# A streaming-encoder layer on one core: four runs of filler products taken out, the last projection's rows turned before their norm, experts ranked by logits, squares in four narrow pieces

## The chip, the cores and the metric

The kernel runs on one core of one Trainium2 chip. The metric is the device time of one execution in microseconds (us). The chip's engines appear under their short names: PE (TensorE, matrix products), ACT (ScalarE), DVE (VectorE), POOL (GpSimd), SP (SyncE, which issues most of the transfers) and the DMA engines that carry them. A q behind a name (PEq, SPq) means the engine's own instruction queue.

## The reference, cut to what matters

One encoder layer is computed for 512 prompt rows and 128 decode rows (8 streams of 16), 640 rows of 1024 in all: five tiles of 128 rows.

```python
# per layer
a = mixer(rmsnorm(x, g_mix))         # n @ w_in, forgetting attention | differential attention, @ w_o
h = x + a
q = rmsnorm(h, g_mem_q) @ w_mq
h = h + mem_attention(q, mk, mv) @ w_mo      # mk, mv = rmsnorm(mem, g_mem_kv) @ w_mk, @ w_mv
h = h + hier_moe(rmsnorm(h, g_ffn))

# in the mixer
diff_o = rmsnorm(diff_o, g_diff) * (1 - lam_init)      # over the 128 values of one head

def rmsnorm(x, g):
    return x * rsqrt(mean(x * x) + EPS) * g

def hier_moe(x):                     # 640 rows
    g_logits = x @ w_group + b_group             # 4 groups
    g_idx = argmax(g_logits); g_p = softmax(g_logits)[g_idx]
    e_logits = (x @ w_erouter + b_erouter)[group g_idx]      # 8 of 32 experts
    top_p, top_i = top_k(softmax(e_logits), 2)
    gate = g_p * top_p / sum(top_p)
    # rows sorted by expert, padded to blocks of 128
    # block: (silu(xb @ w1[e]) * (xb @ w3[e])) @ w2[e], times gate, added to its row
```

The outputs are the two normalized row sets and the new keys, values and forget logits.

## The kernel before

The program is a row of blocks, one behind the other, with a barrier of all engines between two of them. Inside a block every engine's instructions stand in an order written out by hand, and semaphores tie the engines together; no scheduler moves anything. PSUM has 8 banks. Weights and caches come through a ring of six slots of 2 MB, loaded by SP, which waits for the buffer to be free. The blocks and the stretches they fill in the profiled execution:

| block | does | us from the span's start |
|---|---|---|
| n1, pf, fp, fd | first norm, then projection, prompt attention and decode attention of the forgetting heads | 0 to 218 |
| pd, dp, dd | the same three for the differential heads | 218 to 405 |
| ro | `w_o` projection, residual, norm of memory and of h | 405 to 480 |
| memory block | keys, values and queries of the memory attention | 480 to 590 |
| mp, md | memory attention, prompt and decode | 590 to 676 |
| rm | `w_mo` projection, residual, norm, router logits | 676 to 755 |
| MoE | routing, 18 blocks of expert products, combine, last norm | 755 to 1305 |

Projections run as three products in a rounded fp32 form each (`products`, lines 254 to 256): every operand is split into a high part (ACT, `Split.high`, line 208) and a low rest (DVE, `Split.low`, line 213). A block can be given some of that splitting ahead (`ahead`), done inside the decode attention in front of it.

`warm_up` (line 272) is nine fp32 products of the identity with itself, 18 instructions in the trace, whose result nobody reads. It stands first on PE in pd, ro, the memory block and rm (and elsewhere, as in the decode blocks, where it is left alone).

`residual_block` builds ro and rm. PE goes through ten groups, (tile t, half of the columns). DVE adds the residual when a group's products end (`ev`); ACT squares a whole row, takes the root, DVE the inverse, ACT writes the scaled row `xs` (line 1551), PE turns it by eight transposes (`turn`, line 1490) and DVE reads the turned tile out with its gain (`read_out`, line 1574). The turn of row t-1 stands behind the second half of tile t. In rm the router logits of a tile (line 1479, 16 instructions) stand on PE behind the read-out of that tile, in front of the next turn; SP stores the scaled rows for the experts' gather. In ro two tiles of memory rows are turned behind groups 1 and 2, and tile 1's operand split waits behind that work.

`decode_attention` for dd does eight streams b. In step b PE turns cached keys (line 1067), makes scores (1083), the mix of the two softmax parts (1109) and values (1120, 1124); ACT copies keys (line 1194), makes probabilities (line 1202) and copies of turned parts (1246, 1247). Beside that, ACT squares one prompt tile of four heads per step (128x512, line 1207) and the finished streams in three lots, DVE sums the squares by head (line 1305), makes the mean (1311), ACT the root (1215), DVE the inverse (1316) and the normalized rows (1323).

The MoE block's start on DVE is a chain of small operations on 128 x (5 tiles x few) values, each waiting for the one before (`link`): logits plus bias (2055), group (2058 to 2064), softmax of the chosen group's eight expert logits (2066 to 2073), first and second expert (2049 to 2052, 2076 to 2081), the 0/1 matrix M (2085) that PE sums to ranks (1913 to 1918); behind M stand the gates (2087 to 2090). Later the rows are gathered by an indirect DMA, and blocks of 128 rows run up products (1960), a turn (1968) and down products (1977), while weights of 16 expert pairs stream through the ring.

Of the kernel before, what the change touches and what calls it, by code (L numbers as in the profile page):

```python
# [19 lines left out]
ALU = mybir.AluOpType  # L20
# [55 lines left out]
def build(nc, a):  # L76
# [37 lines left out]
    with top:  # L114
# [8 lines left out]
        tri = sb(top, "tri", [P, P])  # L123
        landed = [sem(top, f"landed{i}") for i in range(SLOTS)]
# [379 lines left out]
        def project_block(tag, nT, nH, qX, kX, qS, kS, vN, st, c0, chunk_range, fox, k_out, v_out, lamcol=None,  # L504
# [3 lines left out]
            with ExitStack() as c:  # L508
# [41 lines left out]
                with nc.Block() as block:  # L550
# [40 lines left out]
                    def _(pe):  # L591
                        warm_up(ps[0])
# [369 lines left out]
        def decode_attention(tag, kind, qS, kS, vN, out_to, c0, CT=None, lamcol=None, chunk_range=None, room=None,  # L962
# [14 lines left out]
            with ExitStack() as c:  # L977
# [47 lines left out]
                with nc.Block() as block:  # L1025
# [161 lines left out]
                    def _(act):  # L1187
# [21 lines left out]
                        def square_streams(b0, b1):  # L1209
                            act.wait_ge(ocd, b1)  # L1210
                            square(TP * DH + b0, b1 - b0, ob[:, b0:b1, :])
# [20 lines left out]
                        for b in range(NB):  # L1232
                            if diff and b == TP + 1:
                                roots(1, 0, FIRST)
# [15 lines left out]
                            if diff:  # L1250
                                if b < TP:
                                    square(b * DH, DH, prompt[:, b, :].rearrange("p (h d) -> p h d", h=DH))
                                if b == TP:
                                    square_streams(0, 4)
                                if b == NB - 1:
                                    square_streams(4, NB - 1)
                                if b >= NB - 2:
                                    for x in range(2):
                                        move(2 * (b - NB + 2) + x)
                        if diff:  # L1260
                            square_streams(NB - 1, NB)
# [5 lines left out]
                    def _(dve):  # L1267
# [34 lines left out]
                        def sums(n, i0, i1):  # L1302

                            dve.wait_ge(squared, n)
                            ins = nc.vector.reduce_sum(ss[:, i0:i1], sq[:, i0:i1, :], AX)
                            if i1 in (FIRST, TP * DH + NB):
                                link(ins)

                        def means(i0, i1):
# [3 lines left out]
                        def inverses(i, i0, i1):  # L1313

# [48 lines left out]
                        for b in range(NB):  # L1363
# [17 lines left out]
                            if diff and b == TP + 1:  # L1381
                                inverses(1, 0, FIRST)
# [7 lines left out]
                        if diff:  # L1390
                            sums(TP + 2, FIRST, TP * DH + NB - 1)
                            sums(TP + 3, TP * DH + NB - 1, TP * DH + NB)
                            means(FIRST, TP * DH + NB)
                            inverses(2, FIRST, TP * DH + NB)
# [5 lines left out]
        def residual_block(tag, xT, hN, c0, chunk_range, gain, load=None, mem=None, rows=None,  # L1400
                           router=None, hrows=None, ahead=None, blank=None, next_w=None):
# [9 lines left out]
            with ExitStack() as c:  # L1411
# [5 lines left out]
                rs = sb(c, tag + "rs", [P, nj])  # L1417
# [19 lines left out]
                with nc.Block() as block:  # L1437
# [36 lines left out]
                    def _(pe):  # L1474
# [7 lines left out]
                        def turn(n):  # L1482

                            pe.wait_ge(scaled, n + 1)
                            if n:
                                pe.wait_ge(read, n)
                            if router is not None and n > nm:
                                logits(n - 1 - nm)
                            for k in range(KT):
                                ins = nc.tensor.transpose(ps[6 + k // 4][:, (k % 4) * P:(k % 4 + 1) * P],  # L1490
                                                          xs[:, n % 2, k * P:(k + 1) * P], ident[:, :])
                            ins.then_inc(turned, 1)

                        warm_up(ps[0])
                        for g, (t, half) in enumerate(groups):
# [15 lines left out]
                            if half == 1 and t:  # L1511
# [9 lines left out]
                    def _(act):  # L1521
# [4 lines left out]
                        for n in range(nj):  # L1526
# [19 lines left out]
                            if n >= 2:  # L1546

                                act.wait_ge(turned, n - 1)
                                if rows is not None:
# [862 lines left out]
```

## Time and profile before

| | us |
|---|---|
| time, median of 3 runs | 1303.97 |
| lowest and highest of them | 1303.79, 1307.3 |
| the profiled execution, its own time | 1306.79 |
| its span in the trace | 1305.0 |
| PE busy in the span | 1121.2 (86%) |
| DVE busy | 451.8 (35%) |
| ACT busy | 309.8 (24%) |
| POOL busy | 75.9 (6%) |
| mean granted clock of PE, of full speed | 0.947 |

The three plain runs lie 3.5 us apart; the profiled execution is one more of the same program. The span runs from the first to the last instruction; the 1.8 us between span and time lie around it. Busy times are sums over instructions, and they overlap between engines. A granted clock of 1.00 is 2.4 GHz, 0.50 is 1.2 GHz. In a timeline, the bracket behind a row is the idle time of that engine before it and what ended it.

### The profile page before, as it was taken

To read this page: it belongs to the slowest core of one execution; us is meant where nothing else is said; L and a number is where in the kernel's file an instruction comes from. 1 tells how busy PE (TensorE), PEld (TensorE's weight loads), DVE (VectorE), ACT (ScalarE), POOL (GpSimd) and SP (SyncE) were. 2 spreads that over 40 slices of the span, in tenths; PEclk is the share of its full clock that TensorE was granted. 3 is DMA by queue.
4 is the path that set the end of the run, shared out by engine and by line. 5 is a ranking of instruction groups with operands and counts; after the bars stand their busy time and mean duration, and the time that the engine had idled before them with its cause. 6 is when DMAs were issued, how large, how long until landed. Compare 5 with 4: busy or idle time off the path is not lost. (4 is left out here: it accounts for less than half of the span.)

```text
span 1305.0 us, 16788 instructions
## 1 busy us (share of the span) xinstructions
PE 1121.2 (86%) x6452; PEld 735.2 (56%) x6453; DVE 451.8 (35%) x1038; ACT 309.8 (24%) x679; POOL 75.9 (6%) x109
## 2 busy tenths in 40 slices
PE   5999989998878979998899938999999988877770
PEld 4978557777556867997668834444444433322230
DVE  5432644534865454504563251111111111111106
ACT  7120634302556343304353100000000000000002
POOL 3110002000000000000000000000000000000003
PEclk9999999999988989999999959999999988999895
DMA  8113322235208525414173279999999999999987
GB/s 281 72 54 140 142 75 76 74 105 192 102 12 325 232 66 213 180 65 194 54 286 134 81 293 428 426 429 426 388 426 425 430 428 428 427 429 428 427 341 255
DMA packets 73275, 325.79 MB, mean 250 GB/s; under 512 B 17233, under 2 KB 18018, under 8 KB 60930
## 3 DMA queue, kind: packets, MB, share of 16 engines
q1 hardware_dynamic: 64082, 299.81, 57.2%
q0 software_dynamic: 5104, 13.15, 2.8%
q10 hardware_dynamic: 4032, 12.06, 2.3%
q8 instruction: 38, 0.62, 0.2%
q14 instruction: 19, 0.16, 0.0%
HBM read 294.52 MB, written 35.15 MB: 253 GB/s over the span
## 5 line engine op out<-in xcount | busy, mean ns | idle before, releaser
L1960 PE MATMUL bank<-ring,xT 128*64 128x512 f32 x1152 | 267.4, 622 | 38.9 <-DMA ring<-in_w 37.4
L1960 PEld LDWEIGHTS bank<-ring,xT 128*64 128x64 f32 x1152 | 97.7, 143 | 206.0 <-issue 185.2
L1977 PE MATMUL bank<-ring,hT 128*64 128x512 f32 x576 | 127.6, 594 | 16.2 <-ACT hT L2012 14.1
L2182 DVE TENSOR_TENSOR sg<-bank,sg 128x512 f32<-128x512 f32 x18 | 12.4, 692 | 282.9 <-PE bank L1960 282.9
L1977 PEld LDWEIGHTS bank<-ring,hT 128*64 128x64 f32 x576 | 47.6, 137 | 83.7 <-issue 83.7
L213 DVE TENSOR_TENSOR ring_r<-ring,ring_r 128x512 fp32r<-128x512 f32 x128 | 80.3, 684 | 21.0 <-ACT ring_r L208 20.8
L254 PE MATMUL bank<-ring_r,nH_r 128*128 128x512 f32 x200 | 80.6, 403 | 0.3 <-PE bank L256 0.3
L256 PE MATMUL bank<-ring_r,nT_r 128*128 128x512 f32 x200 | 78.9, 395 | 0.0
L255 PE MATMUL bank<-ring_r,nH_r 128*128 128x512 f32 x200 | 78.8, 394 | 0.0
L208 ACT CAST ring_r<-ring 128x512 fp32r<-128x512 f32 x128 | 70.3, 617 | 35.6 <-PEq L1677 22.8
L2008 ACT ACTIVATE sg<-bank 128x512 f32<-128x512 f32 x18 | 10.8, 597 | 261.5 <-PE bank L1960 261.5
L256 PE MATMUL bank<-ring_r,mixT_r 128*128 128x512 f32 x160 | 63.3, 396 | 0.0
L2187 DVE COPY yb<-bank 128x512 f32<-128x512 f32 x18 | 12.4, 691 | 132.0 <-PE bank L1977 132.0
L2012 ACT COPY hT<-bank 128x512 f32<-128x512 f32 x18 | 10.6, 586 | 177.3 <-PE bank L1968 177.3
L272 PE MATMUL bank<-ident 128*128 128x128 f32 x320 | 44.1, 300 | 6.2 <-PEq L112 3.3
L272 PEld LDWEIGHTS bank<-ident 128*128 128x128 f32 x320 | 42.2, 214 | 8.1 <-issue 8.0
L256 PEld LDWEIGHTS bank<-ring_r,nT_r 128*128 128x128 f32 x200 | 37.5, 188 | 9.3
L254 PEld LDWEIGHTS bank<-ring_r,nH_r 128*128 128x128 f32 x200 | 37.6, 188 | 8.8 <-issue 0.5
L255 PEld LDWEIGHTS bank<-ring_r,nH_r 128*128 128x128 f32 x200 | 37.6, 188 | 8.3
L254 PE MATMUL bank<-qnH_r,ring_r 128*128 128x320 f32 x128 | 39.7, 310 | 0.7 <-PE bank L256 0.7
L255 PE MATMUL bank<-mixT_r,ring_r 128*128 128x320 f32 x128 | 39.5, 309 | 0.0
L256 PE MATMUL bank<-qnH_r,ring_r 128*128 128x320 f32 x128 | 39.5, 309 | 0.0
(400 smaller groups left out, 1784.8 us busy)
## 6 DMA issues: line engine op xcount, KB each, us to landing
ring<-in_w SPq DMA_DIRECT2D x96, 2048.0 KB, 30.9
ring<-in_w_in SPq DMA_DIRECT2D x6, 2048.0 KB, 11.5
expert_rows<-rozero SPq DMA_DIRECT2D x1, 10240.0 KB, 34.8
expert_rows<-yb ACTq DMA_DIRECT2D x18, 512.0 KB, 10.2
ring<-in_cache_mem_k SPq DMA_DIRECT2D x8, 1024.0 KB, 7.2
ring<-in_cache_mem_v SPq DMA_DIRECT2D x8, 1024.0 KB, 8.3
ring<-in_cache_fox_k SPq DMA_DIRECT2D x8, 512.0 KB, 6.4
ring<-in_cache_fox_v SPq DMA_DIRECT2D x8, 512.0 KB, 7.7
```

The costliest lines, as they stand in the source:

```text
L208: nc.scalar.copy(r32(dst), src).then_inc(self.high_done, 1)
L213: nc.vector.tensor_tensor(r32(x), x, r32(high), ALU.subtract).then_inc(self.low_done, 1)
L254: nc.tensor.matmul(out, r32(xh), r32(yh), start=first, stop=False)
L255: nc.tensor.matmul(out, r32(xh), r32(yl), start=False, stop=False)
L256: return nc.tensor.matmul(out, r32(xl), r32(yh), start=False, stop=last)
L272: nc.tensor.matmul(bank[:, 0:P], ident[:, :], ident[:, :], start=True, stop=True)
L1960: ins = nc.tensor.matmul(ps[2 + i][64 * x:64 * x + 64, :], xT[:, k, 64 * x:64 * x + 64], w(2 * i + x, t)[:, k, :], start=k == 0, stop=k == ...
L1977: ins = nc.tensor.matmul(ps[5 + half][64 * x:64 * x + 64, :], hT[:, k, 64 * x:64 * x + 64], w(4 + x, t)[:, k, half * 512:(half + 1) * 512] ...
L2008: nc.scalar.activation(sg[:, :], ps[2][:, :], ACT.Silu).then_inc(silu_done, 1)
L2012: nc.scalar.copy(hT[:, :, :], ps[4][:, :].rearrange("p (k n) -> p k n", k=ET)).then_inc(hT_ready, 1)
L2182: nc.vector.tensor_tensor(hh[:, :], ps[3][:, :], sg[:, :], ALU.mult).then_inc(hid_done, 1)
L2187: nc.vector.tensor_copy(yb[:, 0:512], ps[5][:, :])
```

## The change

1. **Filler products out.** `warm_up` no longer stands in front of ro, rm and the memory block, nor in front of a projection whose operands were split ahead, which is pd.
2. **Narrow squares in dd.** A prompt tile's square becomes four instructions of 128x128, each with an accumulator output that gives the sum of squares of its head; a stream's square follows one step behind its values. The DVE sums are gone; the first root stands at the end of step 4 on ACT (before: at the start of step 5), and the inverse follows directly behind the mean on DVE.
3. **Turn earlier, and unnormalized in rm.** The turn and read-out of row t-1 stand behind the first half of tile t (in ro, tile 1 keeps the second half). In rm PE turns the plain rows `hN`; the factor of each row is kept in `rinv`, so the turn waits for the residual only, and the logits of tile n-1 stand before each turn n.
4. **Routing.** The logits are multiplied by `rinv`, then the bias is added. The second softmax is gone: the first expert is the largest logit, it is masked by -1e30, and the second is the largest of the rest. The gate needs one exponential of a difference; it, the group's softmax sum and the gate products stand behind M. The copy of the triangle matrix goes from DVE to POOL.

```diff
@@ project_block
-                        warm_up(ps[0])
+                        if ahead is None:
+                            warm_up(ps[0])
@@ decode_attention, ACT
-                        def square(i, n, src):
-                            nc.scalar.activation(sq[:, i:i + n, :], src, ACT.Square).then_inc(squared, 1)
+                        def square(i, src):
+                            nc.scalar.activation(sq[:, i, :], src, ACT.Square, accum_out=ss[:, i:i + 1]).then_inc(squared, 1)
...
                                 if b < TP:
-                                    square(b * DH, DH, prompt[:, b, :].rearrange("p (h d) -> p h d", h=DH))
+                                    for h in range(DH):
+                                        square(b * DH + h, prompt[:, b, h * P:(h + 1) * P])
+                                if b:
+                                    square_stream(b - 1)
                                 if b == TP:
-                                    square_streams(0, 4)
+                                    roots(1, 0, FIRST)
@@ decode_attention, DVE
-                            if diff and 0 < b <= TP:
-                                sums(b, (b - 1) * DH, b * DH)
                             if diff and b == TP:
-                                sums(TP + 1, TP * DH, FIRST)
-                                means(0, FIRST)
-                            if diff and b == TP + 1:
-                                inverses(1, 0, FIRST)
+                                means(1, 0, FIRST)
@@ residual_block, PE (DVE's read_out likewise)
-                            pe.wait_ge(scaled, n + 1)
                             if n:
                                 pe.wait_ge(read, n)
-                            if router is not None and n > nm:
-                                logits(n - 1 - nm)
+                            if router is not None and n:
+                                logits(n - 1)
+                            if router is not None:
+                                pe.wait_ge(ev, 2 * n + 2)
+                            else:
+                                pe.wait_ge(scaled, n + 1)
+                            src = xs[:, n % 2, :] if router is None else hN[:, n, :]
-                        warm_up(ps[0])
-                            if half == 1 and t:
+                            if t and half == (1 if t == 1 and nm else 0):
                                 turn(nm + t - 1)
@@ moe_block, DVE
-                        link(v.tensor_copy(trib[:, :], tri[:, :]))
-                        link(v.tensor_tensor(L, LOGITS..., router_bias..., ALU.add))
+                        link(v.tensor_tensor(L, LOGITS..., bc(rinv[:, :], 36), ALU.mult))
+                        link(v.tensor_tensor(L, L, router_bias..., ALU.add))
...
-                        v.tensor_tensor(e8[:, 0], e8[:, 2], bc(s5[:, 4], EPG), ALU.subtract).then_inc(exponents_in, 1)
-                        dve.wait_ge(exponents, 2)
-                        link(v.reduce_sum(s5[:, 5], e8[:, 1], AX))
-                        link(v.reciprocal(s5[:, 5], s5[:, 5]))
-                        link(v.tensor_tensor(e8[:, 3], e8[:, 1], bc(s5[:, 5], EPG), ALU.mult))
-                        link(v.reduce_max(s5[:, 6], e8[:, 3], AX))
-                        first(e8[:, 4], e8[:, 3], s5[:, 6], ...)
+                        first(e8[:, 4], e8[:, 2], s5[:, 4], ...)
```

Where the order moves, at three places. First the end of rm on PE, from the last three products of tile 4's second half on (lines 254 to 256, later 255 to 257: products; 1490 or 1478: a turn; 1479 or 1463: the logits of a tile). Before:

```order
L254 MATMUL bank<-ring_r,rmxH_r 128x512
L255 MATMUL bank<-ring_r,rmxH_r 128x512
L256 MATMUL bank<-ring_r,mixT_r 128x512
L1479 MATMUL bank<-router,mixT 128x36 x8
L1490 MATMUL bank<-ident,rmxs 128x128 x8
L1479 MATMUL bank<-router,mixT 128x36 x8
L1490 MATMUL bank<-ident,rmxs 128x128 x8
L1479 MATMUL bank<-router,mixT 128x36 x8
```

After:

```order
L255 MATMUL bank<-ring_r,rmxH_r 128x512
L256 MATMUL bank<-ring_r,rmxH_r 128x512
L257 MATMUL bank<-ring_r,mixT_r 128x512
L1463 MATMUL bank<-router,mixT 128x36 x8
L1478 MATMUL bank<-ident,hN 128x128 x8
L1463 MATMUL bank<-router,mixT 128x36 x8
```

Behind the last product stand one turn and two logits where two turns and three logits stood; the other turn and logits now stand between the two halves of tile 4, and the turns read `hN` in place of `rmxs`.

Next a step of dd on ACT, b = 1 (`ddsq`: squares, `ddss`: their sums, `ddo`: a stream's values, `nT`: the prompt tile). Before:

```order
L1246 COPY ddan<-bank 32x128
L1247 COPY ddat<-bank 128x256
L1207 ACTIVATE ddsq<-nT 128x512
L1202 ACTIVATE ddp,ddrs<-bank,ddmx 128x272
L1194 COPY nH<-bank 128x2x256
```

After:

```order
L1246 COPY ddan<-bank 32x128
L1247 COPY ddat<-bank 128x256
L1209 ACTIVATE ddsq,ddss<-nT 128x128 x4
L1209 ACTIVATE ddsq,ddss<-ddo 128x128
L1204 ACTIVATE ddp,ddrs<-bank,ddmx 128x272
L1196 COPY nH<-bank 128x2x256
```

Five squares stand in front of the next step's probabilities and keys, where one stood.

Last the routing on DVE, from the chosen group's expert logits to the second expert's first operation (names are the tiles whose room is reused: `xT`, `yb`). Before:

```order
L2066 TENSOR_REDUCE xT<-xT 128x40
L2067 TENSOR_REDUCE yb<-xT 128x5
L2068 TENSOR_TENSOR xT<-xT,yb 128x40
L2070 TENSOR_REDUCE yb<-xT 128x5
L2071 RECIPROCAL yb<-yb 128x5
L2072 TENSOR_TENSOR xT<-xT,yb 128x40
L2073 TENSOR_REDUCE yb<-xT 128x5
L2049 TENSOR_TENSOR xT<-xT,yb 128x40
L2050 TENSOR_TENSOR xT<-xT,route 128x40
L2051 TENSOR_REDUCE yb<-xT 128x5
L2052 TENSOR_TENSOR xT<-xT,yb 128x40
L2076 SCALAR_TENSOR_TENSOR xT<-xT 128x40
```

After:

```order
L2051 TENSOR_REDUCE xT<-xT 128x40
L2052 TENSOR_REDUCE yb<-xT 128x5
L2037 TENSOR_TENSOR xT<-xT,yb 128x40
L2038 TENSOR_TENSOR xT<-xT,route 128x40
L2039 TENSOR_REDUCE yb<-xT 128x5
L2040 TENSOR_TENSOR xT<-xT,yb 128x40
L2055 SCALAR_TENSOR_TENSOR xT<-xT 128x40
```

The five rows of the softmax, L2068 to L2073 and the wait for ACT's exponential among them, are gone, and the ranking of the experts starts directly behind the largest logit.

## Rows read from the trace of the kernel before

**Rows 1.** Timeline around the start of pd: start us, us, engine, line, operation, count.

```profile
218.55 2.25 PE L272 MATMUL bank<-ident 128*128 128x128 f32 x18 [0.30 <-PEq L1025]
219.18 2.50 DVE L213 TENSOR_TENSOR ring_r<-ring,ring_r 128x512 fp32r<-128x512 f32 x4 [1.36 <-ACT ring_r L208]
220.56 0.48 PE L254 MATMUL bank<-ring_r,nH_r 128*128 128x512 f32 x1
```

**Rows 2.** ACT and DVE groups by shape, dp and dd: count, busy us, mean ns.

```profile
L899 ACT ACTIVATE nH<-bank,dpmx 128x128 f32<-128x128 f32 x8 | 2.9, 368 | 2.5 <-DVE dpmx L949 2.4
L899 ACT ACTIVATION_READ_ACCUMULATOR nH<-bank,dpmx 128x1 f32 x32 | 6.3, 197 | 0.0
L1207 ACT ACTIVATE ddsq<-nT 128x512 f32<-128x512 f32 x4 | 2.5, 630 | 0.0
L1305 DVE TENSOR_REDUCE ddss<-ddsq 128x4 f32<-128x512 f32 x5 | 3.3, 679 | 0.0
```

**Rows 3.** ACT's timeline in dd, the copy in the middle of a step.

```profile
374.40 0.26 ACT L1246 COPY ddan<-bank 32x128 f32<-32x128 f32 x1 [1.18 <-PE bank L1109]
```

**Rows 4.** PE's timeline in ro: tile 1's first product, the last turn's wait.

```profile
421.46 0.50 PE L254 MATMUL bank<-ring_r,roxH_r 128*128 128x512 f32 x1 [1.58 <-DVE mixT_r L213]
475.10 1.30 PE L1490 MATMUL bank<-ident,roxs 128*128 128x128 f32 x5 [4.19 <-DVE mixT L1574]
```

**Rows 5.** PE's timeline where the memory block starts.

```profile
480.37 4.18 PE L272 MATMUL bank<-ident 128*128 128x128 f32 x18 [3.33 <-PEq L112]
484.20 0.72 PE L254 MATMUL bank<-ring_r,mqT_r 128*128 128x512 f32 x1
```

**Rows 6.** Stretches: length, PE, PEld, DVE, ACT, POOL busy, granted clock, DMA share, GB/s.

```profile
475.00:480.30 5.30, 1.94 (x8) 1.57 (x8) 1.29 (x2) 0.00 (x0) 0.00 (x0) 0.50 0.00 0
480.40:484.10 3.70, 3.70 (x17) 3.70 (x18) 3.11 (x6) 3.70 (x8) 0.00 (x0) 0.50 0.29 35
676.40:678.50 2.10, 2.06 (x19) 2.09 (x19) 1.44 (x3) 2.09 (x5) 0.00 (x0) 1.00 0.46 40
744.70:755.10 10.40, 8.98 (x40) 8.46 (x40) 1.29 (x2) 0.00 (x0) 0.00 (x0) 0.50 0.13 50
```

**Rows 7.** Timeline of rm: its start, then its end.

```profile
677.06 1.29 DVE L213 TENSOR_TENSOR mixT_r<-mixT,rmxH_r 128x512 fp32r<-128x512 f32 x2 [2.83 <-ACT rmxH_r L208]
678.44 0.48 PE L254 MATMUL bank<-ring_r,rmxH_r 128*128 128x512 f32 x1
740.52 1.87 PE L1479 MATMUL bank<-router,mixT 128*128 128x36 f32 x16
742.23 1.07 PE L1490 MATMUL bank<-ident,rmxs 128*128 128x128 f32 x8
744.73 3.60 PE L1479 MATMUL bank<-router,mixT 128*128 128x36 f32 x16 [1.43 <-ACT rmxs L1551]
750.11 1.29 DVE L1574 TENSOR_TENSOR mixT<-bank,gcol 128x512 f32<-128x512 f32 x2 [5.49 <-PE bank L1490]
751.46 3.62 PE L1479 MATMUL bank<-router,mixT 128*128 128x36 f32 x16 [1.38 <-DVE mixT L1574]
```

**Rows 8.** The chain of waits through the routing: start us, us, what.

```profile
758.67 0.21 DVE xT L2068
...
760.09 0.21 DVE xT L2049
...
763.00 0.34 DVE rM L2085
...
764.93 0.19 DVE yb L2095
```

**Rows 9.** Stretches of the MoE block, columns as in rows 6.

```profile
794.00:930.00 136.00, 130.68 (x630) 55.67 (x630) 18.31 (x28) 8.39 (x13) 7.71 (x13) 1.00 1.01 427
930.00:950.00 20.00, 19.43 (x96) 8.43 (x92) 3.06 (x5) 1.13 (x2) 0.19 (x1) 1.00 0.88 360
1028.00:1229.00 201.00, 164.96 (x720) 63.21 (x717) 21.11 (x34) 7.70 (x13) 7.18 (x12) 0.92 1.01 428
```

More of the change, by code:

```diff
@@ L123, in build @@
         tri = sb(top, "tri", [P, P])
+        rinv = sb(top, "rinv", [P, T])
         landed = [sem(top, f"landed{i}") for i in range(SLOTS)]
@@ L1300, in turned, with means @@
                                 nc.vector.tensor_copy(out_to[p, j, o:o + n * TD].rearrange("p j (b n) -> p j b n", b=n), src[p, x])
[L1302 to L1309, printed above, removed]
+                        def means(i, i0, i1):
+                            dve.wait_ge(squared, i1)
                             nc.vector.tensor_scalar(ss[:, i0:i1], ss[:, i0:i1], 1.0 / W, EPS, ALU.mult, ALU.add).then_inc(mean, 1)
-                        def inverses(i, i0, i1):
                             dve.wait_ge(root, i)
@@ L1390, in _ @@
                         if diff:
[L1391 to L1394, printed above, removed]
+                            means(2, FIRST, TP * DH + NB)
                             normalize(TP + 1)
@@ L1400, in residual_block @@
         def residual_block(tag, xT, hN, c0, chunk_range, gain, load=None, mem=None, rows=None,
-                           router=None, hrows=None, ahead=None, blank=None, next_w=None):
+                           router=None, hrows=None, ahead=None, blank=None, next_w=None, factor=None):
             nm = 2 if mem is not None else 0
@@ L1546, in _ @@
                             if n >= 2:
-                                act.wait_ge(turned, n - 1)
-                                if rows is not None:
+                                if rows is None:
+                                    act.wait_ge(turned, n - 1)
+                                else:
                                     act.wait_ge(written[n % 2], 16 * (n // 2))
@@ L1602, in _ @@
                                 read_out(g - 1)
-                            if half == 1 and t:
+                            if t and half == (1 if t == 1 and nm else 0):
                                 read_out(nm + t - 1)
@@ L1908, in _ @@
                     def _(pe):
[L1909 removed]
+                        pe.wait_ge(cleared, 3)
                         pe.wait_ge(picked, 1)
@@ L2003, in _ @@
                         act.wait_ge(exponents_in, 2)
-                        nc.scalar.activation(e8[:, 1], e8[:, 0], ACT.Exp).then_inc(exponents, 1)
+                        nc.scalar.activation(s5[:, 6], s5[:, 5], ACT.Exp).then_inc(exponents, 1)
                         def silu(q):
@@ L2052, in first @@
                             link(v.tensor_tensor(dst, eq, bc(tmp, n), ALU.is_equal))
-                        link(v.tensor_copy(trib[:, :], tri[:, :]))
-                        link(v.tensor_tensor(L, LOGITS[:, 0:T * 36].rearrange("p (t n) -> p t n", t=T),
-                                             router_bias[:, :].unsqueeze(1).broadcast_to([P, T, 36]), ALU.add))
+                        link(v.tensor_tensor(L, LOGITS[:, 0:T * 36].rearrange("p (t n) -> p t n", t=T), bc(rinv[:, :], 36),
+                                             ALU.mult))
+                        link(v.tensor_tensor(L, L, router_bias[:, :].unsqueeze(1).broadcast_to([P, T, 36]), ALU.add))
                         g = L[:, :, 0:NG]
@@ L2067, in _ @@
                         link(v.reduce_max(s5[:, 4], e8[:, 2], AX))
[L2068 to L2076 removed]
+                        first(e8[:, 4], e8[:, 2], s5[:, 4], route[:, R_EXPERT:R_EXPERT + EPG], EPG, e8[:, 7], s5[:, 1])
+                        link(v.scalar_tensor_tensor(out=e8[:, 6], in0=e8[:, 4], scalar=-1e30, in1=e8[:, 2], op0=ALU.mult,
                                                     op1=ALU.add))
@@ L2085, in _ @@
                         v.tensor_tensor(M[:, :, :], oh[:, 0], oh[:, 1], ALU.add).then_inc(picked, 1)
-                        link(v.tensor_tensor(s5[:, 8], s5[:, 6], s5[:, 7], ALU.add))
+                        v.tensor_tensor(s5[:, 5], s5[:, 7], s5[:, 4], ALU.subtract).then_inc(exponents_in, 1)
+                        dve.wait_ge(exponents, 1)
+                        link(v.reduce_sum(s5[:, 2], g4[:, 1], AX))
+                        link(v.reciprocal(s5[:, 3], s5[:, 2]))
+                        dve.wait_ge(exponents, 2)
+                        link(v.tensor_scalar(s5[:, 8], s5[:, 6], 1.0, None, ALU.add))
                         link(v.reciprocal(s5[:, 8], s5[:, 8]))
-                        link(v.tensor_tensor(s5[:, 9:11], s5[:, 6:8], s5[:, 3].unsqueeze(1).broadcast_to([P, 2, T]), ALU.mult))
-                        link(v.tensor_tensor(gate[:, :, :], s5[:, 9:11], s5[:, 8].unsqueeze(1).broadcast_to([P, 2, T]), ALU.mult))
+                        link(v.tensor_tensor(gate[:, 0], s5[:, 3], s5[:, 8], ALU.mult))
+                        link(v.tensor_tensor(gate[:, 1], gate[:, 0], s5[:, 6], ALU.mult))
                         iota = route[:, R_BLOCK:R_BLOCK + NE]
@@ L2316, in build @@
                 router = sb(c2, "router", [P, KT, NG + NE])
-                residual_block("rm", nT, hN, W_MO, (48, 50), 3, rows=xs, router=router, hrows=hrows,
+                residual_block("rm", nT, hN, W_MO, (48, 50), 3, rows=xs, router=router, hrows=hrows, factor=rinv,
                                ahead=rm_ahead)
```

26 lines of the change are left out of this document (8 added, 18 removed).

## The prediction

> **What bounds the kernel now.** I read the stretches first, then the timeline of PE at each place that the diff touches, then the chain of waits through the routing. Blocks are separated by barriers, so a block that ends earlier lets all behind it start earlier, as long as nothing there waits for a stream of its own. The MoE block is the one that could. From 794 to 930 PE is busy 130.68 of 136 us, but DMA stands at 1.01, too [rows 9]. In the stretch 930 to 950 DMA falls to 0.88 and PE stays at 19.43 of 20: there the transfers wait for PE to free buffers, so the stream's position is set by PE's. From 1028 on DMA is at 1.01 and PE at 164.96 of 201 us: the stream is the bound to the end of the expert loop. A loop that starts x earlier frees its buffers x earlier, the stream passes 940 us x earlier, and the end moves by x. So I pass gains ahead of the loop on one to one. Outside the MoE block, PE, its clock and small serial chains bound the touched places.
>
> **Fillers in pd.** The fillers begin at 218.55 and the first product stands at 220.56 [rows 1]. Four of its eight input slices were split ahead; DVE delivers the other four from 219.18 on in 2.50 us, the first at about 219.8. PE can start at 218.53; twelve products at even a filler's price (2.25/18 = 0.125 us) last to 220.0, and they have four times its columns, so PE does not run into the split. The gain is 220.56 - 218.53 = **2.0**. In case operands are late after all it is 1.0.
>
> **Squares in dd.** A wide square takes 0.630 us. For the narrow one with an accumulator the nearest row is an exponential of the same width with one: 0.368 us, with 0.197 for reading the accumulator, which may or may not overlap the next [rows 2]. Four are 1.47 us if it does, 2.26 if it does not: +0.84 or +1.63 a step. A stream's square adds 0.37 or 0.57 from step 1 on. ACT idles 1.18 us a step, waiting for PE [rows 3]. The low price, +1.21, just fills this; the high one, +2.2, exceeds it by 1.0 in each of about four steps. I take the low price, since accumulator reads elsewhere stand under the next instruction; some delay of keys and probabilities, about 0.5 in all, still reaches PE. On DVE the seven sums (five at 0.679) vanish. Two of them stood ahead of the first mean and two ahead of the last, so the last root comes some 0.7 earlier. Net **+0.2**, from -3 to +0.9.
>
> The Trainium skill, "ScalarE: Activation LUTs", section "What ACT_TABLE_LOAD costs", puts an instruction with immediate scale at 186 ns and 0.833 ns per element, of which about 93 ns overlap back to back, and states no price for the accumulator. By it four narrow squares would be about 0.80 us and the wide one 0.52, an estimate, so +0.28 a step and a gain in dd near the upper end; the rows' 0.630 and 0.368 are above both, and I keep the rows.
>
> **ro.** PE would start 2 us earlier, but tile 1's first product waits at 421.46 for DVE's split of tile 1, itself behind ACT's memory norms [rows 4]. What PE gains ahead of that it gives back there: zero. If that chain shortens too, up to 2.0. At the end the last turn waits 4.19 us, until 475.10, for DVE's read-out of the row in front. Read out half a tile sooner, this is no longer late; the scaled row is next. One read-out lasts 1.29 [750.11 in rows 7], the upper bound; the lower is zero. I take **0.5**.
>
> **The memory block.** Its 18 fillers take 4.18 us where pd's take 2.25 [rows 1, 5]; the granted clock is 0.50 from 475.0 to 484.1 [rows 6], so PE is at 1.2 GHz there. Real products start at 480.37 in place of 484.20. PE's clock would still be at half for them: 3.83 us at half speed do the work of 1.92. I take **1.9**. If the clock comes up at once it is 3.8; if it stays low a good deal longer with real products, 0.4.
>
> **rm.** At the entry the operand of the first product is ready at 677.06 + 0.65 = 677.7, against 678.44 [rows 7]: 0.7. The end is the larger part. Before, from the last product (ends about 740.7) on: logits, turn, a halt of 1.43 for ACT's scaled row, logits, turn, a halt of 1.38 for DVE's read-out, logits to 755.08. The clock is 0.50 from 744.7 on [rows 6], so the last two logits take 3.60 and 3.62 instead of 1.87 [rows 7]. After: one turn and one logits (1.87 + 1.07, less 0.4 overlap: 2.5) move into the products of tile 4, whose end shifts to 740.7 - 0.7 + 2.5 = 742.5. Logits follow at once, at 1.87 since PE has not stopped: 744.2. The turn needs only the residual: 745.2. Read-out 1.3: 746.5. Last logits 1.87 or 3.62: 748.4 or 750.1, against 755.08. That is 6.7 or 5.0 with the entry's 0.7. The store of the last scaled rows ends in this neighbourhood too, and PE has halted before the last logits, so I lean low: **5.5**.
>
> **Routing.** Removed: 758.67 to 760.09, five DVE operations and ACT's exponential, 1.42 [rows 8], and the group's sum and reciprocal, two at about 0.21. Added: a multiplication by `rinv`, in the place of the triangle's copy, +0.05. The gates grow from four to seven operations, 7 x 0.21 = 1.5 us with one exponential; they stand behind M, which ends at 763.34, while DVE next works on PE's ranks at 764.93, so 1.59 us of PE's work hides them. If they stuck out they would cost 0.3. Triangle and constants on POOL are needed only at M. Gain 1.42 + 0.42 - 0.06 = **1.8**.
>
> **The sum.** 2.0 + 0.2 + 0.5 + 1.9 + 5.5 + 1.8 = 11.9 us. The profiled execution took 1306.79, so it would be 1294.9; it stands 2.8 above the median of the runs shown, 1303.97, from which I get **1292.1**.
>
> **Rivals.**
>
> (B) *The clock.* Taking fillers away leaves real products at half speed in more places. For: PE is at 0.50 in the last ten us of rm and in front of the memory block [rows 6]. Against: pd, ro and rm are entered at full speed, as rm's entry stretch shows at 1.00 [rows 6], with the decode blocks' fillers still in front. Its price is 1.5 in the memory block, 0.5 in rm's end, and 2 where a tail or an entry falls: gain 8, time 1296.
>
> (C) *ACT becomes dd's bound.* By the high price of rows 2 dd loses 3.0 in place of gaining 0.2: gain 8.7, time 1295.3.
>
> (D) *The slower side: the fillers were what brought the clock up.* If each of the four blocks then enters at 0.50 and stays there for a stretch S, each costs S/2. The longest low stretches in the rows are 9.1 (475.0 to 484.1) and 10.4 us (744.7 to 755.1). Four of 10 us cost 20, of which the memory block's 1.9 is already in the sum: 11.9 - 18.1 = -6, time 1310. It decides against the change once S passes about 7 us in all four. Against it: three of the four fillers ran at 2.25 or at 1.00 from their first row, so the clock was up before them, and dense products follow at once.
>
> In "TensorE: Matmul & The Clock Gate", Part 1, section "What's actually happening", the Trainium skill says that the default state is throttled and that activity releases the throttle. By that rule (D) stands if filler activity cannot be replaced by products, and falls if any products will do; the low stretches of rows 6, with PE busy 1.94 of 5.30 us, agree with the default.
>
> (E) *More than counted.* Memory block 3.8, rm 6.7, ro 1.3 and some of its entry: gain 16, time 1288.
>
> (F) *The stream doesn't follow.* If the weights' transfers bind from the start of the MoE block on, rm's and the routing's gains stay in front of it. Against it is the 0.88 at 930 to 950 [rows 9]. Only routing and rm's 7.3 would be lost: gain 4.6, time 1299.4.
>
> **How the numbers follow.** Chances: the forecast 0.56, B 0.14, C 0.10, D 0.04, E 0.08, F 0.05, and 0.03 for something at no change. A difference of 0.3% is 3.9 us, about what a measurement of this kernel can tell from no change; the bound is 1300.06. F lies just on it, so part of it counts as same. Faster 0.91, same 0.05, slower 0.04. The range runs from E to F's near side, 1288 to 1299.
>
> **What would show it.** Right: real products at about 218.5 in pd and at once in the memory block, with the granted clock at 0.50 for some 4 us there; PE's logits at the end of rm without a halt behind products and rm shorter by 5 to 6; M some 1.8 sooner after the barrier with DVE waiting for PE's ranks; a dd block of the same length with ACT's idle time gone; the stretch from the first expert product to the end as long as before. Wrong: granted clocks of 0.50 at the entries of pd, ro or rm; PE waiting in dd for ACT's keys; the expert loop longer by what the blocks ahead gained.

## The result, and the profile after

| | before | changed |
|---|---|---|
| time, median, us | 1305.31 (4 runs) | 1286.90 (4 runs) |
| lowest and highest | 1303.79, 1307.3 | 1285.82, 1289.12 |
| profiled execution, span | 1305.0 | 1285.1 |
| mean granted clock of PE in it | 0.947 | 0.955 |

The ratio is 0.986 (95% interval 0.9839 to 0.9881): 18.4 us faster, where 11.9 were forecast; 1286.9 lies below the range that began at 1288.

Both profiles, cut at one and the same instruction near the start of each block, give the account below (fp, dp and mp at DVE's first reduction, MoE at POOL's clearing of `xg`, the others at their first instruction, M at its own start). In brackets is how much of a block had the granted clock at 0.50, summed from the trace's clock records.

| from the start of | before, us | changed, us | gain | forecast |
|---|---|---|---|---|
| pf (to fp) | 104.1 (0.0) | 103.1 (0.0) | 1.0 | 0 |
| pd (to dp) | 95.1 (0.0) | 91.6 (0.0) | 3.5 | 2.0 |
| dd (to ro) | 48.6 (13.7) | 44.3 (6.8) | 4.3 | 0.2 |
| ro and memory block (to mp) | 186.3 (10.2) | 182.7 (10.2) | 3.6 | 2.4 |
| rm (to MoE) | 79.3 (11.6) | 74.3 (3.0) | 5.0 | 5.5 |
| routing (to M) | 7.3 (7.3) | 5.4 (5.4) | 1.9 | 1.8 |
| M to the end | 542.0 (84.6) | 539.8 (82.4) | 2.2 | 0 |

POOL's clearing stands 0.15 us further behind MoE's barrier in the changed kernel; counted from barrier to barrier rm gains 5.1 (78.9 to 73.8) and the routing 1.7 (7.7 to 5.9). The first norm took 1.3 us more, and the blocks left out are equal within 0.1. The last row is none of the change's: a second profile of the kernel before has 539.8 there, too.

The places that the prediction named, in the changed kernel. The timeline of PE where pd and the memory block start, and where rm ends (start us, us, engine, line, operation):

```profile
218.94 0.47 PE L255 MATMUL bank<-ring_r,nH_r 128*128 128x512 f32 x1 [0.30 <-PEq L1027]
471.58 0.77 PE L255 MATMUL bank<-ring_r,mqT_r 128*128 128x512 f32 x1 [3.48 <-PEq L112]
472.15 0.63 PE L256 MATMUL bank<-ring_r,mqT_r 128*128 128x512 f32 x1
...
731.92 1.95 PE L1463 MATMUL bank<-router,mixT 128*128 128x36 f32 x16 [0.30 <-PE bank L257]
733.70 1.07 PE L1478 MATMUL bank<-ident,hN 128*128 128x128 f32 x8
736.15 2.97 PE L1463 MATMUL bank<-router,mixT 128*128 128x36 f32 x16 [1.38 <-DVE mixT L1562]
```

In pd the product stands right behind the barrier (compare [rows 1]). In the memory block it does, too, and lasts 0.63 where a product at full clock lasts 0.39: real products now run in the low clock that the fillers ran in [rows 5]. At rm's end the halt for ACT's scaled row [rows 7] is gone, and logits, turn and logits take 7.2 us behind the last product.

The chain of waits through the routing, its first row, the first expert's ranking, M:

```profile
739.42 0.36 DVE xT L2042
...
742.15 0.21 DVE yb L2052
...
742.38 0.21 DVE xT L2037
...
745.30 0.34 DVE rM L2064
```

The ranking follows the largest logit at once, where 1.42 us lay between them [rows 8].

### The profile page after: what moved, and what is told of

It is laid out like the page before. It is cut to its first block and busy times, and to the rows that moved or that the text cites. A ratio compares the mean times of both kernels' runs of the same rounds, so it can differ in the third digit from the quotient of the medians.

```text
span 1285.1 us, 16676 instructions
## 1 busy us (share of the span) xinstructions
PE 1105.2 (86%) x6380; PEld 724.2 (56%) x6381; DVE 447.6 (35%) x1027; ACT 313.0 (24%) x720; POOL 75.1 (6%) x110
## 5 line engine op out<-in xcount | busy, mean ns | idle before, releaser
L1965 PEld LDWEIGHTS bank<-ring,hT 128*64 128x64 f32 x576 | 47.6, 137 | 83.7 <-issue 83.7
L256 PE MATMUL bank<-ring_r,nH_r 128*128 128x512 f32 x200 | 78.1, 390 | 0.0
L273 PE MATMUL bank<-ident 128*128 128x128 f32 x248 | 34.8, 304 | 1.9 <-PEq L288 1.6
L1069 PE MATMUL bank<-ident,ring 128*128 128x128 f32 x256 | 33.4, 281 | 3.2 <-PEq L799 3.2
## 6 DMA issues: line engine op xcount, KB each, us to landing
expert_rows<-yb ACTq DMA_DIRECT2D x18, 512.0 KB, 10.2
```

Source lines behind the costliest of these rows:

```text
L256: nc.tensor.matmul(out, r32(xh), r32(yl), start=False, stop=False)
L273: nc.tensor.matmul(bank[:, 0:P], ident[:, :], ident[:, :], start=True, stop=True)
L1069: ins = nc.tensor.transpose(bank(b, g)[:, jj * PAST + k * P:jj * PAST + (k + 1) * P], cached(b, 0)[:, k, (2 * g + jj) * P:(2 * g + jj + 1) ...
L1965: ins = nc.tensor.matmul(ps[5 + half][64 * x:64 * x + 64, :], hT[:, k, 64 * x:64 * x + 64], w(4 + x, t)[:, k, half * 512:(half + 1) * 512] ...
```

## Experiments

**Second profiles of both kernels.** Unchanged code; what is an execution's own, and what the kernel's?

> The kernel before, unchanged, as a second profile of the same program. The block dd took 48.6 us in the first profile (44.4 after the change) with PE's granted clock at 0.50 for 13.6 us of it (6.9 after). Theory A, the low clock in dd is a matter of the single execution: dd comes out different here, between 45.4 and 48.6 us, with less low clock than 13.6 us if it is shorter, and low stretches at other places. Theory B, the narrow squares alone make dd 4 us shorter: dd takes 48.6 us again within 0.3. A second point: wide products followed each other at 0.236 us in the projections of before and at 0.232 after; if that belongs to the execution, it may be either here, if to the kernel, 0.236.

> The changed kernel, unchanged, as a second profile. Theory A: dd between 44.4 and 47.6 us, with the low clock at other places than in the first profile. Theory B: 44.4 within 0.3. The other blocks as in the first profile within 0.3 us: pd 2.0 shorter than before, rm 4.9, routing 1.9.

Measured: 1305.8 and 1286.54 us. dd took 48.6 (13.7) and 44.3 (6.8), the low clock at the same places in the block as in the first profiles, and the wide products kept the pace that each kernel had. So both belong to the kernel and not to the single execution; theory A falls in this form. In the runs below it reads: where a block meets the low clock differs from kernel to kernel.

**Narrow squares alone.** The kernel before with this part only:

```diff
-nc.scalar.activation(sq[:, i:i + n, :], src, ACT.Square)
+nc.scalar.activation(sq[:, i, :], src, ACT.Square, accum_out=ss[:, i:i + 1])   # four per prompt tile; no DVE sums
```

> The kernel before with the narrow squares of dd alone. Theory A (the squares' own part is the root 0.6 us sooner, the inverse 0.3 and the last sums 0.2, steps 0.1 longer): 1.0 us faster, about 1304, not to be told from before by the time; in the profile, from the end of step 4 on dd is about 1 us ahead of where its low clock stretches put it. Theory B: dd 4.2 us shorter, about 1301. Steps 1 to 4 go from 3.25 us to 3.3 to 3.4 each in both.

Measured: 1306.8, ratio 1.001 (0.9993 to 1.0027): no difference. dd was 45.9 (10.2), 2.7 shorter with 3.4 us less low clock, but fd in front of it, untouched, met 6.8 us in place of 3.4 and took 1.6 more.

**The old squares in the changed kernel.**

```diff
-nc.scalar.activation(sq[:, i, :], src, ACT.Square, accum_out=ss[:, i:i + 1])
+nc.scalar.activation(sq[:, i:i + n, :], src, ACT.Square)      # and DVE's sums, as before
```

> The changed kernel with the wide squares and DVE sums of before in dd. Theory A, the narrow squares are worth 1.0 and the rest of dd's gain is PE's granted clock, which the earlier start of the block moves: dd takes 45 to 46 us (before 48.6, changed 44.4) with 6.9 us of low clock, time 1288. Theory B, the narrow squares bring the 4.2: dd takes 48.6, time 1291.

Measured: 1291.4 (ratio to before 0.9876, 0.9824 to 0.9929, four runs from 1286.4 to 1294.9); dd 48.5. These are theory B's numbers, but dd had 13.7 us of low clock in place of 6.8, so by itself this run decides nothing. The wide squares did not bring that clock: in after_mem (below), with narrow ones, it lies at the same places, 4.7 to 11.5 and 35.4 to 42.2 us behind dd's start. The stretches of dd in five kernels, columns as in rows 6, the granted clock being the third number from the end; in this order: before, rinv_only (below, wide squares), sq_only, changed, after_mem (below, narrow squares):

```profile
356.90:405.50 48.60, 38.27 (x420) 27.60 (x420) 30.76 (x97) 25.85 (x63) 3.36 (x12) 0.86 0.23 74
355.50:402.70 47.20, 37.56 (x420) 27.54 (x420) 30.77 (x97) 25.67 (x63) 3.34 (x12) 0.89 0.23 83
359.90:405.80 45.90, 37.53 (x420) 27.09 (x420) 27.34 (x90) 29.25 (x104) 3.35 (x13) 0.89 0.24 81
353.90:398.20 44.30, 36.29 (x420) 26.22 (x420) 27.31 (x90) 29.25 (x104) 3.36 (x12) 0.92 0.25 82
354.80:402.50 47.70, 38.58 (x420) 27.65 (x420) 27.43 (x90) 29.45 (x104) 3.35 (x12) 0.86 0.22 75
```

At the same clock the squares are worth about 1: at 0.86, 48.6 against 47.7; at 0.89, 47.2 against 45.9. With one code dd goes from 47.7 at 0.86 to 44.3 at 0.92. Over all profiles the wide squares have 47.6 to 48.6 with 13.7 us of low clock and 46.9 to 47.2 with 10.2, the narrow ones 46.9 to 48.0, 45.9 to 46.5, and 44.3 to 45.9 with 6.8; no profile has the wide ones there. So of dd's 4.3 us about 1.0 is the squares; the 3.3 that are left are put down to the clock, by comparison over kernels and not by one run.

**The place of the operands.** `rinv` is a tile of 20 bytes a partition. In this program allocation goes in steps of 32 bytes, so all tiles behind it move by 32; the stationary operands of the projections (`nT`, `nH`, `mixT` and others) lay 32 bytes off a multiple of 64 and now lie on one. Four kernels move them and do nothing else:

```diff
         tri = sb(top, "tri", [P, P])
+        rinv = sb(top, "rinv", [P, T])     # rinv_only: before, 20 bytes, unused
+        pad = sb(top, "pad", [P, 16])      # before_pad64: before, 64 bytes
+        pad = sb(top, "pad", [P, 8])       # after_pad32: changed, 32 bytes more
+        pad = sb(top, "pad", [P, 16])      # after_align128: changed, 64 bytes more
```

> The kernel before with one tile more of 20 bytes a partition (the place of rinv, never used): every tile allocated behind it moves by 32 bytes, so that the stationary operands of the projections start on a multiple of 64 bytes instead of 32 off it. Theory A, the place of these operands sets the pace of wide products: 0.232 us from one to the next in pf, pd, ro and the memory block, where before has 0.236; pf shorter by 1.0, pd by 1.2, ro and memory block together by about 1.0, some 3 us in all, about 1301, plus or minus 3 by PE's clock in the decode blocks. Theory B, the pace came from another part of the change: 0.236 and no difference.

> The kernel before with an unused tile of 64 bytes: everything behind it moves by 64 bytes and keeps its offset from a multiple of 64. Theory A: wide products at 0.236 as before. Theory B, any other place or a larger distance to the ring is what counts: 0.232.

> The changed kernel with an unused tile of 32 bytes, which puts the operands back to 32 off a multiple of 64. Theory A: wide products at 0.236, and some 3 us slower than the changed kernel, about 1290. Theory B: 0.232 and 1287.

> The changed kernel with an unused tile of 64 bytes, so that the stationary operands start on multiples of 128 bytes instead of 64. If 64 is all that matters: wide products at 0.232, the time of the changed kernel within 0.3%. If a larger multiple helps too: below 0.230, and some 2 us or more faster.

| kernel | offset of `nT` | pace in pd, us | pf, us | time |
|---|---|---|---|---|
| before | 32 off 64 | 0.2333 | 104.1 | 1305 |
| before_pad64 | 32 off 64 | 0.2330 | 104.0 | 1306.7 (one run) |
| after_pad32 | 32 off 64 | 0.2330 | 104.0 | 1293.1 |
| rinv_only | on 64 | 0.2292 | 103.1 | 1302.0 |
| changed | on 64 | 0.2291 | 103.1 | 1286.9 |
| after_align128 | on 128 | 0.2278 | 102.7 | 1289.9 |

The pace is the mean distance between the starts of wide products in pd, over 338 distances below 0.3 us (the recorded 0.236 and 0.232 took in distances up to 0.35). Seven products in a row, first and last, of after_pad32 and then of rinv_only:

```profile
224.78 0.39 PE L258 MATMUL bank<-ring_r,nT_r 128*128 128x512 f32 x1
...
226.18 0.39 PE L258 MATMUL bank<-ring_r,nT_r 128*128 128x512 f32 x1
```

```profile
224.76 0.39 PE L255 MATMUL bank<-ring_r,nH_r 128*128 128x512 f32 x1
...
226.13 0.39 PE L255 MATMUL bank<-ring_r,nH_r 128*128 128x512 f32 x1
```

Six distances are 1.40 and 1.37 us. In rinv_only pf is 1.0 shorter, pd 1.4, ro and the memory block 1.7: 4.1 us, and its time is 0.9966 (0.9948 to 0.9984) of before; in its profile dd, with less low clock, is 1.4 shorter besides and the stretch from M 1.7 longer. Theory A holds for these blocks. In rm, whose tiles move by the same bytes, it does not: the wide products at full clock follow each other at 0.2320 to 0.2331 us with 32 off, at 0.2318 on 64 and at 0.2332 on 128. after_pad32 (ratio 0.9905, 0.9872 to 0.9938) lost 6 in place of 3; it also met more low clock (next). The larger multiple quickens products once more, by 0.6%, and yet that kernel is 3 us slower than the changed one (0.9884, 0.9863 to 0.9905, with dd at 45.9).

**Filler products, and what a shift does.** All four back in the changed kernel; only the memory block's; then pd's alone taken from before; 5 of 9 left there; 4 or 7 of 9 put back in the changed kernel:

```diff
+warm_up(ps[0])                                   # after_fill: four places; after_mem: memory block
-warm_up(ps[0])                                   # pd_only: before, pd
+warm_up(ps[0], 9 if ahead is None else 5)        # before_fill5; after_pd4 and after_pd7: 4, 7 in the changed kernel
```

> The changed kernel with the filler products back in front of the four blocks. Theory A: slower than the changed kernel by 2.0 in pd, 0.7 at rm's entry, 1.9 in the memory block and 0 in ro, 4.6 us together, about 1291.5. Rival C, the fillers' absence also moved PE's low clock out of dd (by starting it 2 us sooner): 4.6 plus some 3 us in dd, about 1294.5, with dd's first key turns at half speed again.

Measured: 1294.8 (ratio 0.9916, 0.9883 to 0.9948), 7.9 slower than the changed kernel: theory A's 4.6 is too little, and C's 7.6 fits the sum but not the places. In the profile pd lost 2.0, dd 1.5 where C has 3, fd 1.3, rm 1.1, ro and the memory block only 0.5, and the stretch from M to the end, which no edit touches, 4.5; the first norm was 1.1 quicker.

> The changed kernel with the filler products back in front of the memory block alone. By the prediction's step: memory block 1.9 longer, 1288.8. Rival: the clock comes up during the fillers as it does during real products and sooner, so only 0.5 is lost there. Theory A adds up to 3 us by what the shift does to rm and the expert loop.

Measured: 1294.6 (0.9913, 0.9882 to 0.9944). The block itself agrees with the rival: ro and memory together are 183.2 against 182.7. PE's timeline there:

```profile
475.33 3.99 PE L273 MATMUL bank<-ident 128*128 128x128 f32 x18 [3.33 <-PEq L112]
479.08 0.48 PE L255 MATMUL bank<-ring_r,mqT_r 128*128 128x512 f32 x1
479.40 0.39 PE L256 MATMUL bank<-ring_r,mqT_r 128*128 128x512 f32 x1
```

The clock is up by the first product, after 6.8 us of low clock around the block's start, against 10.2 in the changed kernel. Against versions without fillers that also had 6.8 (after_pd7, after_oldturn: 181.1 and 181.4) the fillers cost 1.8 to 2.1. The rest of the 7.7 us is not in this block: dd, whose code and all code ahead of it is the changed kernel's, took 47.7 (13.7) in place of 44.3 (6.8), and the stretch from M to the end 542.9 in place of 539.8.

> The kernel before without the filler products in front of pd, nothing else. Both theories: pd 2.0 shorter. Theory A (where dd's start lies against PE's low clock decides a part of dd): dd, still with wide squares, starts 2 us sooner after the same work, its low clock is less than the 13.6 us of before and it takes 45.5 to 47.3 us in place of 48.6; 1301 in all. Theory B (dd's length comes from its own instructions): dd 48.6, 1303.3 in all.

> The kernel before with 5 of the 9 filler products in front of pd (10 of 18 instructions): dd starts 1.0 us sooner. Theory A: the first low stretch of dd is 3.4 us or none instead of 6.8, and dd takes 46.5 to 47.5. Theory B: 48.6.

Measured: pd_only 1304.7, ratio 1.0001 (0.9987 to 1.0015), no gain; before_fill5 1300.3 in its one run. pd was 2.0 and 0.9 shorter as reckoned, dd 47.1 (10.2) and 46.9 (10.2): theory A's values. But fd in front of pd, untouched, had 10.2 and 6.8 us of low clock in place of 3.4, and took 3.2 and 1.6 more. The profiled execution of pd_only was the fastest of its ten, 1299.3; where the others lost pd's 2 us is not shown.

> The changed kernel with 4 of the 9 filler products back in front of pd, which shifts everything behind by about 0.9 us. Theory A (the changed kernel lies well against PE's low clock): slower than the changed kernel by more than the shift, 2 to 5 us, so 1289 to 1292, with a mean granted clock of about 0.950 in place of 0.955 and dd at 45.5 to 47. Theory B (its parts are worth more than counted): 1287.8, clock 0.955, dd 44.4.

> As after_pd4 with 7 of the 9, a shift of about 1.6 us. Theory A: 1289 to 1293, not in the order of the shifts. Theory B: 1288.5, dd 44.4.

Measured: 1290.0 (0.9887, 0.9857 to 0.9917) and 1289.1 (0.9888, 0.9847 to 0.9928), dd 46.9 (13.7) and 46.5 (10.2). Both are slower than the changed kernel by more than their shift, as theory A has it, by 2 and by 0.6 us; for the second that is within what its runs scatter.

**The turns at their old places**, in the changed kernel:

```diff
-                            if t and half == (1 if t == 1 and nm else 0):
+                            if half == 1 and t:
                                 turn(nm + t - 1)     # of the scaled rows; logits without rinv
```

> The changed kernel with the turns of ro and rm at their old places, of the scaled rows, and the logits without the factor; no fillers. Theory A: rm 4.2 us longer than in the changed kernel (the part of its 4.9 that is not the entry's 0.7), ro 0.5 to 1.1 longer, the last two logits of rm at 3.6 each again; about 1292. Rival: the low clock at rm's end was what the fillers' absence or the stretch before it decided, and rm is within 1 us of the changed kernel's.

Measured: 1292.2 (0.9911, 0.9886 to 0.9935). rm took 78.1 (10.1): 3.8 longer than in the changed kernel; dd, whose code is the same, had 13.7 us of low clock and took 3.2 more, and ro and the memory block, with 6.8, took 1.3 less. But the old order has two prices. PE's timeline of rm's end in after_oldturn, then in before_fill5, whose rm is the kernel before's:

```profile
733.17 3.09 PE L1463 MATMUL bank<-router,mixT 128*128 128x36 f32 x16 [1.43 <-ACT rmxs L1534]
736.07 1.95 PE L1474 MATMUL bank<-ident,rmxs 128*128 128x128 f32 x8
739.40 3.62 PE L1463 MATMUL bank<-router,mixT 128*128 128x36 f32 x16 [1.38 <-DVE mixT L1557]
```

```profile
744.10 1.95 PE L1479 MATMUL bank<-router,mixT 128*128 128x36 f32 x16 [1.43 <-ACT rmxs L1551]
745.88 1.07 PE L1490 MATMUL bank<-ident,rmxs 128*128 128x128 f32 x8
748.33 1.97 PE L1479 MATMUL bank<-router,mixT 128*128 128x36 f32 x16 [1.38 <-DVE mixT L1574]
```

The halts are the same; where the clock stays up to the block's end, the old order takes 74.6 (pd_only) and 74.7 us from barrier to barrier with the fillers, 0.8 to 0.9 more than the changed rm's 73.8, and about 0.6 of that is the fillers' at the entry (first product 2.04 us behind the barrier, against 1.39). The changed rm still has its last logits in low clock, though, 2.97 us where 1.97 would do. With that 1.0 counted, an estimate, the change is worth 1.9 at full clock, 1.3 of it the turn; the other 3 of rm's 5.1 are tail that no longer runs after the clock has fallen.

**Fillers as a cover for the clock.** In three shifted versions without fillers the clock fell while PE waited for tile 1 in ro (after_pad32, after_align128, after_pd4: ro up to the memory block's first product 75.2 to 75.5 in place of 73.3), and in three rm was entered in low clock (after_pad32, after_align128, align128_pd6: rm 76.1 to 76.2 in place of 74.3). None of the eight profiles with fillers in ro and rm taken up to then shows either; nor do six of the nine kernels without them, so chance is not ruled out. The wait is longer without them; the first product of tile 1 in the changed kernel, against 1.58 in [rows 4], and the stretch behind it in after_align128, columns as in rows 6:

```profile
414.19 0.50 PE L255 MATMUL bank<-ring_r,roxH_r 128*128 128x512 f32 x1 [2.39 <-DVE mixT_r L214]
```

```profile
416.10:419.50 3.40, 3.40 (x10) 2.62 (x9) 1.50 (x4) 2.95 (x5) 0.00 (x0) 0.50 1.03 423
```

Three versions of the kernel with operands on 128 bytes tried to use this:

```diff
+                        warm_up(ps[0], 9 if ahead is None else 6)   # align128_pd6: pd
+                        warm_up(ps[0])                              # align128_res: ro and rm; align128_pd6_res: both
```

> The changed kernel with operands on multiples of 128 bytes and 6 of 9 filler products in front of pd, a shift of 1.3 us, which by theory A puts dd's start back to where the changed kernel has it against the low clock: dd 44.4 in place of 45.9, and a time between 1285 and 1289 against 1289.9 without the shift. Theory B: 1291.2, the shift on top.

> Operands on multiples of 128 bytes as in after_align128 (1289.9), with the filler products back in ro and rm, not in pd and the memory block. If the fillers there keep PE's clock up: ro's low stretch before tile 1 and the low entry of rm are gone, ro 73.3 and rm 75.0 (0.7 for the fillers) in place of 75.2 and 76.2, 1287. If not: rm 76.9, 1290.6.

> As align128_pd6 (1288.6) with the filler products back in ro and rm. If they keep the clock up: rm 75.0 in place of 76.2, ro as it was, 1287.4. If not: 1289.3.

Measured: 1288.6 (0.9872, 0.9842 to 0.9902), 1291.0 (0.988, 0.9853 to 0.9906), 1290.7 (0.9893, 0.9866 to 0.9919). dd came out at 44.3 in align128_pd6, as said. With fillers ro's low stretch was gone (73.6 in place of 75.2) and rm's low clock fell from 8.0 to 4.0 us, rm 75.7 in place of 76.2. In align128_res dd then had 13.7 us of low clock (48.0). The times of both are no better than what was said for "if not", 1290.6 and 1289.3. No version beat the changed kernel.

## Why the prediction was wrong, by its own steps

- **Fillers in pd, 2.0.** Right for the block: 2.0 in pd_only's pd, though its time shows no gain. Of the 3.5 in the table 1.4 is the operands' place.
- **Squares, +0.2.** Mis-sized: about 1.0. The accumulator's reading does stand under the next square. ACT's groups in dd of the changed kernel, by shape:

```profile
L1209 ACT ACTIVATE ddsq<-nT 128x128 f32<-128x128 f32 x16 | 4.7, 298 | 0.0
L1209 ACT ACTIVATION_READ_ACCUMULATOR ddsq<-nT 128x1 f32 x16 | 3.0, 188 | 0.0
```

  Four took 1.2 us, not the 1.47 that I took from the exponential's 0.368. Measured is 1.2 against 0.63, +0.57 a step. The estimate of +0.28 from the Trainium skill, "ScalarE: Activation LUTs", section "What ACT_TABLE_LOAD costs", was too low, too; the measurement decides.
- **dd's clock.** The failing step: I priced the block's instructions and left its clock as it was. It is worth some 3.3 us there. (C), that ACT becomes dd's bound, is not seen: PE's one long wait for ACT in dd went from 2.5 to 2.1 us.
- **ro and memory block, 2.4.** 3.6, of which 1.7 is the operands' place, so 1.9. Against rinv_only ro alone gains 0.7, where 0.5 was said, and the memory block 1.2, where 1.9 was: the clock stayed at 0.50 for 5.9 us of real products, to 477.5, where some 4 were expected. The half-price argument for the memory block holds where the low clock is equally long on both sides (1.8 to 2.1), and gives 0.5 where it is not.
- **rm, 5.5.** Measured 5.1, inside its bounds; but the row that carried it, 3.60 for logits [rows 7], is the clock of one placement. Against the old order at full clock the gain is 0.8 to 0.9, and 1.9 (the estimate above) with full clock on both sides.
- **Routing, 1.8.** Right: 1.7 from the barrier; the gates stayed behind PE's ranks.
- **The expert loop.** That gains pass through one to one is borne out: from M on the changed kernel and the second profile of before are equal. (F) falls.
- **What was not in the sum.** `rinv` was counted as an operand of one operation, +0.05. That it moves every tile behind it is worth 4.1 us in untouched products; no line of the prediction looked there. The range's near end, 1288, was drawn from bounds on the listed terms alone.
- **(B) and (D).** The feared sign came out the other way in the changed kernel, whose runs had a granted clock of 0.9545 (median), where those of before had 0.948 and those of its timed variants 0.9495 to 0.9525 (after_pd7 alone 0.9555), but what (D) feared is seen in ro and in rm of three shifted versions each, at about 2 us a place; that the fillers are what keeps the clock up there is not shown. "TensorE: Matmul & The Clock Gate", section "What's actually happening", in the Trainium skill says that the clock's monitor runs free and does not reset when a kernel starts. The changed kernel and after_mem, with the same code up to the end of dd, did meet the low clock at other places (dd 44.3 and 47.7); but both second profiles repeat the places of the first within 0.2 us from fd to M, which a start free of the kernel would hardly give, and the measurement decides.

The blocks' gains without these come to 2.0 + 1.0 + 1.9 + 5.1 + 1.7 = 11.7, near the forecast's 11.9 by luck of terms, since the squares came out above their term and the memory block and rm below theirs; 4.1 for the operands' place and 3.3 for dd's clock make 19.1, against 18.4 measured. Of rm's 5.1 some 3 are the clock's, too, by the estimate above. What stays open is what sets the low clock's places: kernels with the same code up to a block differ there, while the two that were profiled twice repeat theirs.

## What to carry to other kernels

A new tile, however small, moves those allocated behind it: look at the offsets of TensorE's stationary operands before and after, and test a change of layout by an unused tile. Where PE waits, its granted clock is part of the block's price, and an edit of 0.9 us in pd came with 2.5 us of it in dd (after_pd4); compare block times at equal low clock, over several shifted versions, before crediting an edit. Serial work behind the last dense products is best cut short, since the clock can fall there: the last logits of rm took 1.97 us where it stayed up, 2.97 in the changed kernel and 3.62 where it fell early.

## What the runs showed of the hardware

In pf, pd, ro and the memory block, products of 512 columns followed each other at 0.233 us with the stationary operand 32 bytes off a multiple of 64, at 0.229 on a multiple of 64, and at 0.227 to 0.228 on one of 128. The products of 320 columns in the memory block, in which the moved tile is the other operand, stayed at 0.147 in all of them, and rm's products of 512 columns at 0.232 to 0.233 without following the offset. So the offset alone is not the whole rule; whether the stationary operand's load is what quickens was not separated.
